# Seven decay products scaled on ScalarE, one wide query convolution, and four weight places that are new or open sooner

**Profile.** One profiled execution on the slowest core, in us unless ns is written; L12 is line 12 of the kernel. 1 busy time (PEld: TensorE's weight loads), 2 busy tenths in 40 slices (PEclk: granted clock), 3 DMA queues, 4 the chain that ended last, 5 costly groups with the idle time before them and its releaser, 6 DMA issues.

```text
span 395.6 us, 7331 instructions; the slowest of 8 cores (392.1 to 395.6 us)
## 1 busy us (share of the span) xinstructions
PE 368.8 (93%) x2861; PEld 279.8 (71%) x2861; DVE 206.3 (52%) x454; ACT 166.1 (42%) x429; POOL 25.1 (6%) x34
## 2 busy tenths in 40 slices
PE   6669999999999899998999999999999999999972
PEld 5659999779999889896989466664566663334641
DVE  2875459636778999999454333445164140000003
ACT  3467589779585422244455345744100002111000
POOL 0113000140303000000000000020011000000000
PEclk9567999999999989998799999999999999999998
DMA  6951315213134333328997699999999999999981
GB/s 181 322 175 47 108 64 189 69 53 108 55 108 161 109 104 107 108 69 221 307 320 231 198 305 321 333 297 329 263 330 319 341 330 326 297 348 330 338 261 30
DMA packets 24481, 84.16 MB, mean 213 GB/s; under 512 B 2816, under 2 KB 3712, under 8 KB 24448
## 3 DMA queue, kind: packets, MB, share of 16 engines
q1 hardware_dynamic: 24288, 83.57, 65.4%
q10 hardware_dynamic: 160, 0.13, 0.1%
HBM read 83.42 MB, written 0.26 MB: 212 GB/s over the span
## 4 chain that ended last, share of the span: by engine, by line
PE 65%; DVE 20%; DMA 7%; ACT 3%; issue 3%; SPq 1%; DVEq 0%; ACTq 0%
PE ps L1069 24%; PE ps L989 13%; PE ps L1249 9%; DMA more_h<-in_wstream 5%; DVE cacc L1863 4%; DVE lane_x L2027 3%; DMA xin<-in_xseq 3%; DVE lane_tmp L2024 2%; PE ps L1228 2%; DVE lane_n L2015 2%; PE ps L1184 2%; PE ps L1034 2%; PE ps L1082 2%; PE ps L1097 1%; DVE U L1912 1%
## 5 line engine op out<-in xcount | busy, mean ns | idle before, releaser
L989 PE MATMUL ps<-hT,whi 128*128 128x264 f32 x512 | 102.2, 298 | 0.0
L989 PEld LDWEIGHTS ps<-hT,whi 128*128 128x128 f32 x512 | 82.2, 196 | 1.1 <-issue 0.8
L989 PE MATMUL ps<-hT,low_wst 128*128 128x264 f32 x256 | 74.6, 291 | 0.0
L989 PEld LDWEIGHTS ps<-hT,low_wst 128*128 128x128 f32 x256 | 49.7, 194 | 0.0
L1863 DVE SCALAR_TENSOR_TENSOR cacc<-cbuf,col,cacc 128x528 f32<-128x528 f32 x48 | 36.8, 768 | 6.1 <-ACT cacc L1469 4.6
L1838 DVE TENSOR_TENSOR low_wst<-wst,whi 128x1024 fp32r<-128x1024 f32 x16 | 19.9, 1247 | 15.5 <-ACT whi L1398 15.3
L1579 ACT ACTIVATE stage<-ps 128x512 f32<-128x512 f32 (+1 forms) x13 | 7.1, 544 | 48.0 <-PE ps L1069 47.9
L1462 ACT ACTIVATE cbuf<-ps,col 128x264 f32<-128x264 f32 x26 | 12.4, 477 | 30.8 <-PE ps L989 30.8
L2072 DVE TENSOR_TENSOR hid<-sgate,ps 128x256 f32<-128x256 f32 (+1 forms) x6 | 2.4, 399 | 42.8 <-ACT sgate L1595 42.8
L1034 PE MATMUL ps<-tail,wst 128*128 128x68 f32 (+1 forms) x80 | 15.2, 331 | 4.0 <-DMA wst<-in_wstream 3.4
L1398 ACT ACTIVATE whi<-wst 128x1024 fp32r<-128x1024 f32 x17 | 17.8, 1055 | 1.4 <-PE ps L1020 1.4
(11 more groups left out here) (347 smaller groups left out, 704.9 us busy)
## 6 DMA issues: line engine op xcount, KB each, us to landing
wst<-in_wstream SPq DMA_DIRECT2D x45, 512.0 KB, 6.5
more_h<-in_wstream SPq DMA_DIRECT2D x32, 512.0 KB, 11.9
more_kv<-in_wstream SPq DMA_DIRECT2D x22, 512.0 KB, 10.5
more_u<-in_wstream SPq DMA_DIRECT2D x11, 512.0 KB, 10.4
more_work<-in_wstream SPq DMA_DIRECT2D x10, 512.0 KB, 16.6
more_kdec<-in_wstream SPq DMA_DIRECT2D x8, 512.0 KB, 8.6
more_att<-in_wstream SPq DMA_DIRECT2D x6, 512.0 KB, 13.5
more_xd<-in_wstream SPq DMA_DIRECT2D x4, 512.0 KB, 14.7
```

Source lines behind the costliest of these rows:

```text
L989: mm = nc.tensor.matmul(dst, w, v[:, k, at:at + n], start=start and m == 0, stop=stop and m == 2)
```

**Starting point.**

| what | value |
|---|---|
| time, median of 3 | 398.58 us (398.54 to 399.16) |
| profiled execution | 397.46 us, its span on the slowest core 395.6 us |
| TensorE busy | 368.8 us (93%) |
| VectorE busy | 206.3 us (52%) |
| ScalarE busy | 166.1 us (42%) |
| weight and input bytes | 84.16 MB, mean 213 GB/s |

**Task.**

```python
proj = h @ w_in + b_in
qkv = silu(causal_depthwise_conv(qkv, conv_w))       # 4 taps
g = cumsum(log_a); decay = exp(g_i - g_j)            # i >= j
lmat = strict_lower(beta * (k @ k.T) * decay)
sol = triangular_solve(lmat + I, [v * beta, k * beta * exp(g)])
for each chunk: v_new = u - w @ s; o = q_dec @ s + aqk @ v_new; s = s * gl + k_dec.T @ v_new
merged = sigmoid(mga) * (ya @ w_a) + sigmoid(mgb) * (yb @ w_b)
h = layernorm(ALPHA * h + merged @ w_out + b_out)
h = layernorm(ALPHA * h + (silu(gate) * up) @ w_ffn_out)
```

**Change tried.** ScalarE scales the decay products in seven of ten U steps, and VectorE then multiplies in one wide operation. The eight query convolutions of one head each become one over all heads, after all the column tiles. Places: `q_own` holds a block until the query convolution, `ya` (until the first attention unit's output) and `lane_n` hold one each from the scatter on, and the first `whi` place opens after tile 12 and no longer after tile 15. Some convolved tiles, statistics and normalisations change engine, the fillers BUSY_O and BUSY_Y go to 0, and both the input order and ORDER are new.

```diff
--- before.py
+++ after.py
@@ -52,11 +52,12 @@
 
 TAIL_OWN = P - OWN
 
-STATS_BY = "DDDA"
-XHAT_BY = "ADDA"
-
-TAP_BY = "AADDDAAAAAAAAAAA"
-TRI_BY = "ADDDDDDDDD"
+STATS_BY = "DDDD"
+XHAT_BY = "DDDA"
+
+TAP_BY = "AAADDDAADAAAAAAD"
+G_BY = "AADAADAAAD"
+TRI_BY = "ADADDDDDDD"
 AFFINE_BY = ("AD", "DA", "AD", "DA")
 
 
@@ -89,7 +90,7 @@
 
 RAW = 6
 RING = 4
-MORE = {"h": 8, "kv": 2, "u": 1, "kdec": 1, "xd": 2, "att": 3, "work": 5, "whi": 1}
+MORE = {"h": 8, "kv": 2, "u": 1, "kdec": 1, "xd": 2, "att": 3, "work": 5, "whi": 1, "lanes": 1, "square": 1}
 
 C_IDENT, C_INCL, C_GT, C_ONES, C_PAIR, C_HALVES, C_LEVEL = range(7)
 META_LEVELS = META.bit_length() - 1
@@ -131,14 +132,14 @@
 FOLD_LAG = 2
 
 
-BUSY_O, BUSY_Y, BUSY_MERGED, BUSY_MIX, BUSY_NORM = 12, 4, 0, 6, 8
-
-
-
-
-
-
-INPUT = "s0 s1 x0 t0z30 a01 a00 x1 s2 t1 a10 a11 h1 h0 x2 t2z1 s4 a20z1 l1 a21z4 m0z2 h2 w0 m1 l2 w1 x4 t4 a40 h4 l4 s3 l0 w2 x3 p00 p01 w3 t3 a31 a30 b0 h3 p10 p11 c00 C l3 I c10 w4 b1"
+BUSY_O, BUSY_Y, BUSY_MERGED, BUSY_MIX, BUSY_NORM = 0, 0, 0, 6, 8
+
+
+
+
+
+
+INPUT = "s0z4 x0 s1 t0z30 a01 x1 s2 t1 a00 a10 a11 x2 h1 t2z1 h0 s4z1 a20z1 l1 a21z4 m0z2 h2 w0 m1 l2z2 w1 x4z1 t4 a40 h4 l4 s3 l0 w2 p00 w3 p01 x3 t3 a31 a30 b0 p10 h3 C l3 c00 p11 c10 b1 w4 I"
 INPUT_KINDS = {"s": "stats", "x": "xhat", "t": "turn", "a": "affine", "h": "hi", "l": "lo", "m": "metamix",
                "b": "bahalf", "p": "kvpart", "c": "kvhalf", "w": "split", "I": "inputs", "C": "consts"}
 
@@ -219,10 +220,7 @@
     cols = []
     for b in [*range(B_GQ, B_GROUPS), *range(B_AKV, B_GQ)]:
         cols += [("col", b, k) for k in range(KT)] + [("colend", b)]
-        if b >= B_GQ:
-            cols.append(("qconv", b - B_GQ))
-        if b == B_GROUPS - 1:
-            cols += [("qsilu",), ("hs",)]
+    cols += [("qconv",), ("qsilu",), ("hs",)]
     att = [("values",)] + [("att", a, s) for a in range(NUNITS) for s in range(ATT_STEPS)]
     side = []
     first, last = GROUP_AT["gz", 0], GROUP_AT["wa", 0]
@@ -272,7 +270,7 @@
 
 
 
-ORDER = "m4 f m f m f m f m3 f m f m f2 m3 f m4 f3 m2 f m3 
...
+ORDER = "m6 f3 m f m2 f m f3 m f2 m2 f m f m6 f2 m2 f m f4 
...
 
 
 def plan():
@@ -306,6 +304,9 @@
 assert all(PLACE[step] <= PLACE["turn", META_TILE] for step in ZEROS)
 
 ZWIDE = 224
+
+SCALED = [step[2:] for step in STEPS if step[:2] == ("delta", "g") and G_BY[2 * step[2] + step[3]] == "A"]
+SCALED_RANK = {chunk: rank for rank, chunk in enumerate(SCALED)}
 FIRST_TURN = next(step[1] for step in STEPS if step[0] == "turn")
 
 
@@ -349,12 +350,15 @@
 EARLY_PLACES = {"early_k": (NCH - 1, ("silu", 0)), "early_v": (NCH - 1, ("silu", GH)),
                 "early_stage": (1, ("grpend", GROUP_AT["aq", 0])), "early_z": (1, ("fold", GROUP_AT["gz", 0])),
                 "early_gates": (1, ("fold", GROUP_AT["mgb", 0])),
-                "early_att": (1, min(("values",), ("att", 0, 0), key=PLACE.get))}
+                "early_att": (1, min(("values",), ("att", 0, 0), key=PLACE.get)), "early_q": (1, ("qconv",))}
+
+CLOSINGS = {"lanes": ("att", 0, ATT_STEPS - 1), "square": ("grpend", GROUP_AT["f2", 0])}
 
 
 def region_slots():
 
-    frees = {("h", 0): ("kvhalf", NKV - 1, 1), ("whi", 0): ("kvhalf", NKV - 1, 1),
+    frees = {("h", 0): ("kvhalf", NKV - 1, 1), ("whi", 0): ("kvpart", NKV - RING, 3),
+             ("lanes", 0): ("scatter",), ("square", 0): ("scatter",),
              ("att", 0): ("att", NUNITS - 1, ATT_STEPS - 1), ("work", 0): ("delta", "f", LAST, 1),
              ("xd", 0): ("delta", "b5", LAST, 1)}
     for n in range(1, NCH):
@@ -378,7 +382,8 @@
 def slots_of_blocks():
 
     free = {start + i: (freed, start + i) for _, _, start, more, freed in REGIONS for i in range(more)}
-    ends = {start + i: PLACE[EARLY_PLACES[name][1]] for name, _, start, more, _ in REGIONS if name in EARLY_PLACES
+    closings = {name: step for name, (_, step) in EARLY_PLACES.items()} | CLOSINGS
+    ends = {start + i: PLACE[closings[name]] for name, _, start, more, _ in REGIONS if name in closings
             for i in range(more)}
     slot, before = {}, {}
     for b in WANTED:
@@ -392,10 +397,17 @@
 
 SLOT, BEFORE = slots_of_blocks()
 EARLY = {name: max((DONE_RANK[b] for b in WANTED if start <= SLOT[b] < start + more), default=None)
-         for name, _, start, more, _ in REGIONS if name in EARLY_PLACES}
+         for name, _, start, more, _ in REGIONS if name in EARLY_PLACES or name in CLOSINGS}
+
 
 KV_START = {n: start for name, n, start, _, _ in REGIONS if name == "kv"}
+WORK_START = next(start for name, _, start, _, _ in REGIONS if name == "work")
+OTHERS = [start for name, _, start, _, _ in REGIONS if name in EARLY_PLACES and name not in ("early_k", "early_v")]
 HOME = {s: s for s in range(SLOTS)} | {RAW + i: KV_START[i % (NCH - 1) + 1] + i // (NCH - 1) for i in range(2 * (NCH - 1))}
+HOME |= {s: WORK_START + i for i, s in enumerate(OTHERS)}
+
+HOME |= {next(start for name, _, start, _, _ in REGIONS if name == "lanes"):
+         next(start for name, _, start, _, _ in REGIONS if name == "att")}
 LANDINGS = {b: sum(HOME[SLOT[a]] == HOME[SLOT[b]] for a in WANTED[:n + 1]) for n, b in enumerate(WANTED)}
 
 
@@ -644,11 +656,13 @@
 
         early = {"early_k": slice(0, GH), "early_v": slice(GH, NKV)}
         raws = {"wst": wst, "h": more_h, "xd": more_xd, "att": more_att, "work": more_work}
-        for name, home in (("early_stage", "stage"), ("early_z", "zraw"), ("early_gates", "gate_b"), ("early_att", "sc")):
+        for name, home in (("early_stage", "stage"), ("early_z", "zraw"), ("early_gates", "gate_b"), ("early_att", "sc"), ("early_q", "q_own"),
+                           ("lanes", "ya"), ("square", "lane_n")):
             raws[name] = sb(name, [P, 1, D], place[home])
+        assert (SPLIT_RANK[B_KV + NKV - RING] + 3) % RING == 0
         over_whi = Region(place["whi"], place["hT"])
+        raws["whi"] = over_whi("more_whi", [P, MORE["whi"], D])
         rows_sb = over_whi("rows_sb", [P, NROWS - R_BOUT, GW])
-        raws["whi"] = over_whi("more_whi", [P, MORE["whi"], D])
         lows = {name: sb(f"low_{name}", [P, n, D], place["wst" if name == "wst" else f"more_{name}"], F32R)
                 for name, n in (("wst", RAW),)}
         for n in range(1, NCH):
@@ -718,6 +732,8 @@
         onorm_ready = [sem(f"onorm_ready{g}") for g in range(2)]
         o_ready = [sem(f"o_ready{g}") for g in range(2)]
         q_step = sem("q_step")
+        rho_ready = [sem(f"rho_ready{g}") for g in range(2)]
+        u_scaled = sem("u_scaled")
         q_conv = sem("q_conv")
         q_ready = sem("q_ready")
         z_tanh = sem("z_tanh")
@@ -787,7 +803,7 @@
 
         def ring(b):
 
-            return SPLIT_RANK[b] % RING
+            return (SPLIT_RANK[b] + 3) % RING
 
         def packed(t):
 
@@ -960,14 +976,17 @@
                     sp.dma_start(cst[:, C_INCL:, :], consts[:, C_INCL:C_EIGHTHS, :]).then_inc(const_landed, 16)
                 name, n, _ = region_of(b)
                 if (name, n) not in open_ and name != "wst" and name not in EARLY_PLACES:
-                    if name in ("h", "whi"):
-                        if not open_ & {("h", 0), ("whi", 0)}:
-                            wait_used(sp, B_KV + NKV - 1)
-                            for r in range(R_BOUT, NROWS):
-                                for h in range(2):
-                                    part = rows[r, GW * h:GW * (h + 1)].partition_broadcast(OWN)
-                                    sp.dma_start(rows_sb[OWN * h:OWN * (h + 1), r - R_BOUT, :],
-                                                 part).then_inc(rows_landed, 16)
+                    if name == "whi":
+                        wait_used(sp, B_KV + NKV - RING)
+                    elif name in ("lanes", "square"):
+                        sp.wait_ge(scattered, 1)
+                    elif name == "h":
+                        wait_used(sp, B_KV + NKV - 1)
+                        for r in range(R_BOUT, NROWS):
+                            for h in range(2):
+                                part = rows[r, GW * h:GW * (h + 1)].partition_broadcast(OWN)
+                                sp.dma_start(rows_sb[OWN * h:OWN * (h + 1), r - R_BOUT, :],
+                                             part).then_inc(rows_landed, 16)
                     else:
                         wait_region(name, n)
                     open_.add((name, n))
@@ -1530,6 +1549,18 @@
                         ins.then_inc(tri_ready[2 * n + g], 1)
                     wait_filled(act, *key)
                     nc.scalar.activation(products(n, g, c), bank4(key, c, c), ACT.Exp).then_inc(taken[bank], 1)
+                elif kind == "g":
+                    if G_BY[2 * n + g] == "A":
+                        act.wait_ge(rho_ready[g], 1)
+                        if n:
+                            act.wait_ge(lower_zero, n + (n == LAST))
+                        else:
+                            wait_taken(act, "d", 0, g)
+                        for j in range(4):
```

(53 more changed lines are left out.)

**Estimate beforehand.** VectorE was taken to bound 120 to 189 us, the weight stream what follows. 398.6 less 3 us (VectorE) and 3 us (places) gives 392.6; with 1.5 us lost, 394 us, between 389.5 and 399.5.

**Effect.** New time over old: 0.9945, so faster.

The changed kernel takes 0.9945 of the time of the kernel before (95% interval 0.9924 to 0.9967, 20 executions of each): about 2.2 us faster at 399 us in the mean; the medians are 1.2 us apart.

A forecast was written before the change was run, and what follows sets the result against it.

The forecast's parts named there:

- VectorE's relief: In 120 to 189 us some 7 us of work leave VectorE; TensorE idles only 5 us there, so 3 us counted.
- the places: Weight stream, short of places at 213 to 221 us: two blocks less to wait for at the end, 3 us.
- 1.5 us lost in the new order: Over the whole kernel: a part of both gains is lost in the new order of steps, say 1.5 us.
- The durations of the operations: Query convolution: 32 operations of about 285 ns become 7 of at most about 690; U step: 4 x 342 ns become 0.69 us.
- The net: VectorE's work: 9 to 4.8 us in the query convolution, 4.5 us off U steps, about 1.5 us back; some 7 us leave.
- the U steps: On VectorE, seven of ten U steps become one wide product each, saving 0.65 us each, 4.5 us together.
- the weight stream ended the kernel before: At the kernel's end the weight stream bounds: the last wait on the chain is 17.9 us for a weight block.
- The busywork goes, which the stream hides: Dummy products before the merged branch are removed; the stream hides this, and no time was counted for it.

**Why the prediction missed.**

The change made the kernel 0.55% faster (2.2 us; ratio 0.9945, 0.9924 to 0.9967) where about 4.6 us were forecast: 3 us from VectorE's relief, 3 us from the places, 1.5 us lost in the new order. The terms were nearly all in the wrong place. Two steps failed: the places were to bring 3 us and are not what freed the end, and the clock of the single cores, which cost the slowest core 6 to 8 us, was put at nothing.

**The main cause of the gain is the new order of steps, and it pays only together with VectorE's relief.** The scatter is the step that writes the solved 32x32 blocks back, behind which the recurrence runs. Counted in the two programs, the new order puts 7 group steps of TensorE (four matmuls of 512 columns, 1.01 us each on the chain of waits) and 15 column steps (0.16 us each) ahead of the scatter that stood behind it. Behind it, up to the output norm, that leaves 5 x 1.01 + 15 x 0.16 = 7.5 us less for an engine that was busy all the time, and the stretch shrank from 108.7 to 101.3 us on cores at about the same clock (0.97 and 0.98). The agreement is in part luck: up to the last product ahead of that norm TensorE got 9 us shorter (106.0 to 96.9 us), and its wait for the norm 2 us longer. Two more group steps are gone from the last part. The price is small: the scatter ends about 2 us later (190.1 against 188.4 us in the median of the profiled cores), since TensorE had room ahead of it (on the slowest core 11.1 us idle up to 120 us and 5.1 us up to 189 us, of which 4.6 and 3.3 us were filled), and its clock in 120 to 189 us rose from 0.95 to 1.00. With the old order and all else as changed the kernel took 402.4 us, where the kernel before took 397.1 us.

**The relief of VectorE, 3 us,** was to come from some 7 us less work through an earlier scatter. The durations of the operations were right: the query convolution takes seven operations of 0.69 us instead of 32 of 0.28 us, and a U step of full width takes one of 0.69 us instead of four of 0.34 us. The net was not: VectorE's busy time fell by 2.5 us, from 206.3 to 203.8 us. The short operations of a U step overlap (40 of them, 12.8 us by their durations, kept VectorE busy for 10.4 us), so that the U steps gave 3.0 us and not 4.5; and one more input tile's statistics and normalisation on VectorE, 2.4 us, stood in no term. The scatter came later, not sooner; the relief is what lets TensorE's added work fit. With the U steps and the query convolution in their old form and the new order, VectorE was busy for 210.1 us, the scatter ended 4.4 us later and a typical core took 393.35 us instead of 388.15 us, against 393.6 us in the kernel before: the order alone gained nothing, and nor did the relief alone.

**The places, 3 us, were the wrong cause.** That the weight stream ended the kernel before was right (a last transfer of 17.7 to 18.8 us on all eight cores). But without any of the four place changes the changed kernel takes 397.2 us, has no transfer at its end, and a typical core takes 386.7 us. The new order itself can feed the stream: 7 group blocks and nearly two column blocks are used up before the scatter, so as many places come free sooner, and each is 1.6 us of stream by estimate (512 KB at 330 GB/s). In the new order the share of the transfers at 213 to 221 us is full with the places (1.01) and without them (1.02), where it was 0.57. In the kernel before, three of the places alone shortened a typical core by 0.5 us.

**"The busywork goes, which the stream hides"** fell too, without a price. In the changed kernel no stream hides it: all eight cores show TensorE's clock at about half for some 7 to 10 us around 290 to 310 us, behind its idle time ahead of the output norm (core 6: 0.53 in 300 to 305 and 0.50 in 305 to 310 us). A part of that lies in the idle time itself, which on core 6 lasts to 302.9 us, and costs nothing. With the dummy products back the time was 398.1 us and the last part 94.6 us instead of 93.9: they cost what they keep.

**What halved the gain was not in the prediction at all: TensorE's clock, core by core.** Before, all cores waited for the stream at the end, so that a core that lost 1.4 us to the clock (110.1 against 108.7 us behind the scatter) ended with the others. After, TensorE is the bound to the last matmul, and a core's span follows its clock (2.9 us for 0.01). On three of the eight profiled cores the clock falls at about 260 us, behind an idle of 0.74 us in the attention, and this costs 6 to 8 us (109.1 against 101.2 to 102.8 us). In all executions a quarter of the cores are as long as these, and every one of 18 executions had at least one core at 392.5 us or more. A typical core gained at least 5 us (388.15 against 393.4 to 393.6 us), the slowest 2. Four dummy products in that gap, the one thing changed, brought three of three executions to 393.1 to 394.1 us with no core above 392.2 us. The kernel before took 397.1 us on that chip, so the gain there was 3.8 to 4 us, against 2.2 us with the gap unfilled beside a kernel before of 399.1 us; some 2 us of the step from 398 to 393 us go with the chip.

On the clock the Trainium skill agrees with the rows in one point: the page "TensorE: Matmul & The Clock Gate", section "What's actually happening", has two levels, 1.2 and 2.4 GHz, the lower one being the default that activity lifts; the rows of a stretch of 5 us are at 0.50 or 1.00, with mixed values where a change falls inside it.

What stays open: why the same idle brings the fall on some cores and not on others; core 7 has it at 254 us and stays at 1.00, and in the kernel before all eight cores idle 0.67 to 0.69 us for the same copy near 277 us with no fall. So the idle alone doesn't bring it. The four dummy products also shift what follows by 0.3 us (the shortest cores took 101.6 us behind the scatter instead of 101.3), so that the filled gap and the shift aren't told apart, and the changed kernel itself wasn't run on that chip. That the long cores of the other executions fell at the same point is likely by their spans and clocks, but no trace shows it. Whether the places help on a chip where the stream is slower was not tested. And why the new engines' split makes the scatter 3 to 4 us later in the old order was not looked into.

**What to carry to other kernels.**

On several cores read the spans and clocks of all of them before the page of the slowest: a change that takes a common bound away (here the stream) lets each core's clock through, and the time is the worst of eight draws. When the bound engine has idle time in one stage and none in the next, ask of a new order how many of its steps cross over, and count them; here that count gave 7.5 us for a stretch that got 7.4 us shorter, with two smaller effects that cancelled. Then look whether the engine that feeds the first stage has room: here neither the order nor the relief gained alone. Count every operation that changes engine, in both directions, and take short operations by the engine's busy time and not by the sum of their durations. And ask whether a stream that is short of places is already fed by using blocks earlier, before adding places.

**What was not expected of the hardware.**

An idle of 0.74 us on TensorE, in 7 us of which it was busy for 6.3, was followed on three of eight cores by a fall of the granted clock (0.63 over 14 us on one of them), at a cost of 6 to 8 us; the busy time shows none of it (14.00 of 14 us busy with 59 matmuls instead of 103). With about 1 us of dummy products in its place the clock stayed at 1.00 there on all eight cores. It also stayed at 1.00 on all eight cores of the kernel before, behind an idle of 0.67 to 0.69 us with the same busy time.
